# Two 512-column filler products behind each group pair of the state-space outputs, blocks 0 to 3

### What is the reference?

```python
_, _, h_re, h_im = lax.associative_scan(combine, (ar, ai, bu_re, bu_im), axis=1)
...
y = (jnp.einsum('gcp,blgp->blgc', c_re.astype(f32), h_re)
     - jnp.einsum('gcp,blgp->blgc', c_im.astype(f32), h_im)
     + d_skip.astype(f32) * u)
z = jax.nn.gelu(y)
zz = jnp.einsum('blgc,gce->blge', z, w_glu.astype(f32)) + b_glu.astype(f32)
out = zz[..., :SSM_GROUP] * jax.nn.sigmoid(zz[..., SSM_GROUP:])
```

### Which lines change?

A tile `fillr` of 128 x 512 in fp32r takes the place of the dead first buffer `Xn0` (2 KB a partition). ScalarE fills it once with a copy of `scT` behind the last state input. TensorE waits for it before the outputs. Then, in blocks 0 to 3 only, each of the 4 group pairs of a block is followed by two products of `fillr` with itself, 512 columns each, into PSUM bank 6, which holds nothing at that time. Their result is never read. That is 32 products in all; blocks 4 to 7 are as before.

```diff
+        fillr = at("fillr", [P, CW], W0 + 73728, F32R)
+
         def s_pe(e):
...
             e.wait_ge(S("S_ev"), NX)
+            e.wait_ge(S("fillr"), 1)
 
             def outputs(b):
...
                             if q == 3 and i == 1:
                                 mm.then_inc(S("y_acc"), 1)
+                    for _ in range(2 if b < 4 else 0):
+                        nc.tensor.matmul(ps[6][:, :], fillr[:, 0:P], fillr[:, :], start=True, stop=True)
...
             state_inputs(NX - 1)
+            nc.scalar.activation(fillr[:, :], scT[:, :, :].rearrange("p k i -> p (k i)"), ACT.Copy).then_inc(
+                S("fillr"), 1)
```

### Where does the old version spend its time?

One profiled execution on the slowest core, in us unless ns is written; L12 is line 12 of the kernel. 1 busy time (PEld: TensorE's weight loads), 2 busy tenths in 40 slices (PEclk: granted clock), 3 DMA queues, 4 the chain that ended last, 5 costly groups with the idle time before them and its releaser, 6 DMA issues.

```text
span 3205.3 us, 40818 instructions
## 1 busy us (share of the span) xinstructions
PE 2997.9 (94%) x16417; PEld 2287.8 (71%) x16417; DVE 1387.8 (43%) x2190; ACT 884.8 (28%) x1292; POOL 341.8 (11%) x297
## 2 busy tenths in 40 slices
PE   6999999878888888898899999999999999999997
PEld 2676667644755555786788888888888888888876
DVE  4332222448143343676333344434443344333568
ACT  2221112253242233344322122221222122221224
POOL 1100000170021110121100000000000000010110
PEclk8999999889698989999899999999999999999999
DMA  9756667347589999763222222222222222223352
GB/s 323 256 173 207 200 199 220 79 49 228 130 276 352 342 364 344 268 202 131 80 92 79 86 80 85 79 79 92 80 79 86 86 79 79 86 83 104 102 164 86
DMA packets 249904, 497.63 MB, mean 155 GB/s; under 512 B 48707, under 2 KB 59187, under 8 KB 247979
## 3 DMA queue, kind: packets, MB, share of 16 engines
q1 hardware_dynamic: 239188, 456.38, 44.2%
q0 software_dynamic: 10528, 38.64, 4.1%
HBM read 473.54 MB, written 21.37 MB: 154 GB/s over the span
## 4 chain that ended last, share of the span: by engine, by line
PE 54%; DVE 4%; issue 1%; ACT 1%; DMA 0%; DVEq 0%; ACTq 0%; SPq 0%
PE ps L328 8%; PE ps L329 8%; PE ps L330 8%; PE ps L323 7%; PE ps L325 7%; PE ps L324 7%; PE ps L333 4%; PE ps L332 4%; DMA raw<-in_w_down 0%; DVE xlo L2212 0%; DVE yt L2533 0%; DVE yt L2744 0%; DVE yt L2523 0%; DVE yt L2682 0%; DVE yt L2681 0%
## 5 line engine op out<-in xcount | busy, mean ns | idle before, releaser
L295 DVE TENSOR_TENSOR wlo<-raw,whi 128x1024 fp32r<-128x1024 f32 x361 | 452.1, 1254 | 858.1 <-ACT whi L290 857.8
L290 ACT ACTIVATE whi<-raw 128x1024 fp32r<-128x1024 f32 x361 | 380.9, 1056 | 1138.0 <-PE ps L333 1038.7
L323 PE MATMUL ps<-xhi,whi 128*128 128x512 f32 x1344 | 528.1, 393 | 4.9 <-DVE qT L2888 1.5
L325 PE MATMUL ps<-xhi,wlo 128*128 128x512 f32 x1344 | 524.0, 390 | 0.0
L324 PE MATMUL ps<-xlo,whi 128*128 128x512 f32 x1344 | 523.7, 390 | 0.0
L328 PE MATMUL ps<-whi,rhi 128*128 128x512 f32 x960 | 376.1, 392 | 5.3 <-DVE rsm L2668 3.9
L330 PE MATMUL ps<-wlo,rhi 128*128 128x512 f32 x960 | 374.4, 390 | 0.0
L329 PE MATMUL ps<-whi,rlo 128*128 128x512 f32 x960 | 374.3, 390 | 0.0
L323 PEld LDWEIGHTS ps<-xhi,whi 128*128 128x128 f32 x1344 | 252.8, 188 | 75.8 <-issue 21.1
L325 PEld LDWEIGHTS ps<-xhi,wlo 128*128 128x128 f32 x1344 | 252.7, 188 | 53.2
L324 PEld LDWEIGHTS ps<-xlo,whi 128*128 128x128 f32 x1344 | 253.0, 188 | 51.4
(11 more groups left out here) (562 smaller groups left out, 3703.2 us busy)
## 6 DMA issues: line engine op xcount, KB each, us to landing
pg<-in_cache_k SPq DMA_DIRECT2D x128, 512.0 KB, 8.1
pg<-in_cache_v SPq DMA_DIRECT2D x128, 512.0 KB, 5.6
raw<-in_w_up SPq DMA_DIRECT2D x128, 512.0 KB, 3.5
raw<-in_w_down SPq DMA_DIRECT2D x128, 512.0 KB, 3.5
adr<-in_w_ada SPq DMA_DIRECT2D x127, 512.0 KB, 5.9
raw<-in_w_in SPq DMA_DIRECT2D x64, 512.0 KB, 5.9
raw<-in_w_o SPq DMA_DIRECT2D x49, 512.0 KB, 4.8
ring<-in_w_ada SPq DMA_DIRECT2D x33, 512.0 KB, 7.2
```

Of the source, the lines that this page charges most:

```text
L290: nc.scalar.activation(whi[gl % NW][:, :, :], rawt(g)[:, :, :], ACT.Copy).then_inc(S("w_hi"), 1)
L295: nc.vector.tensor_tensor(wlo[gl % NW][:, :, :], rawt(g)[:, :, :], whi[gl % NW][:, :, :].bitcast(F32), ALU.subtract).then_inc(S("w_lo"), 1)
L323: nc.tensor.matmul(acc[:, :], hw[:, k2, n], hi[:, k, :], start=st, stop=False)
L325: mm = nc.tensor.matmul(acc[:, :], lw[:, k2, n], hi[:, k, :], start=False, stop=en)
```

### How long did it take before?

| what | value |
|---|---|
| median of 3 runs | 3212.46 us |
| profiled execution, its own time | 3207.07 us |
| its span | 3205.3 us |
| TensorE busy | 2997.9 us (94%) |
| VectorE busy | 1387.8 us (43%) |
| ScalarE busy | 884.8 us (28%) |
| first output product of block 0 | 801.06 us |
| first gate product | 843.93 us |
| last output product group of block 7 | 878.75 us |

### What was expected?

TensorE's pace at 1.2 GHz was taken to bound blocks 0 to 3. Slow pairs lose 1.5 us, faster pairs gain 6.9, small products 1.5: 7 us less, or 5 to 6 with a later rise, so 3206.5 us, range 3203 to 3228.

### What happened to the run time?

Run time stayed within half a per cent, up by 0.27%.

The change made the kernel a little slower: 3216.53 us (median of 10 runs, 3213.49 to 3223.36) against 3211.86 us (median of 10, 3201.09 to 3215.33). The ratio is 1.0027, 95% interval 1.0015 to 1.0039, so 4.8 to 12.5 us more. The profiled execution took 3213.49 us; its span is 3211.8 us.

A forecast was written before the change was run, and what follows sets the result against it.

The forecast's parts named there:

- Where the work is bound: Output products of blocks 0 to 3: TensorE's own pace at 1.2 GHz bounds them, so all added product time is paid.
- The rise of the clock: Blocks 0 to 3: fillers raise the clock some 5 us into block 0; pairs take 1.64 us, 7 us saved together.
- The other side: Blocks 0 to 3: mix too thin, clock stays 0.50, 16 pairs pay 14.5 us, 3227 us; chance of over 0.2% slower 0.39.
- TensorE is idle in it long enough for the clock to drop again: The 5.59 us wait for the gate inputs before the gates: it stays, the clock drops, nothing is gained in the gates.

### Why was the prediction wrong?

The main cause of the measured outcome: the 32 filler products ran at 1.2 GHz, 0.85 us for each two of them, on an engine that bounds this stretch, and they did not bring the clock back. The granted clock read 0.50 through blocks 0 to 3 with them as without them. A group pair went from 2.12 to 2.97 us, and the stretch from the first output product to the first transpose of a cached page, which opens the samples' attention, from 98.6 to 113.3 us. The kernel became 0.27% slower (0.15% to 0.39%). With the products taken out again, and the copy and the wait for it kept, the ratio to the kernel before was 0.9992 (0.9978 to 1.0005), so the cost is theirs.

- **Where the work is bound: right.** The forecast said that TensorE's own pace sets blocks 0 to 3, since the load of the gate inputs leaves when block 3 is done, and that what is added there is paid. The added 12.9 us up to that load are 15 pairs times 0.85 us.
- **The rise of the clock: wrong, and it is the step that failed.** "If the fillers raise the clock some 5 us into block 0" is the case that the forecast was built on, because 288-column gate products had raised it within some 4.5 us. From this came a pair of 1.64 us, 7 us saved, and 3206.5 us; the chances beside it leaned the other way, 0.39 for slower and 0.32 for faster. The 4.5 us was one trace's value: over the eight traces the clock rose 3.5 to 9.6 us after the first gate product, and in the kernel after the change 9.6 us after it. Beyond that, what raised the clock in the later runs was a row of large products with nothing small between them, and the change never makes one: behind each two fillers come twelve records of 72 columns. Four behind each pair did not raise it either (a pair of 3.83 us, 0.50 throughout). Eight did, right behind the first row. And the same 32 products as in the change, put as one row of eight in each block, raised it behind the first row: then the pairs took 1.19 us, and the stretch to the first gate product 36.2 us in place of 56.0. So it was neither the kind of product nor their number but the spreading, as far as one trace of each kernel shows.
- **The other side: right in mechanism, too dear.** The forecast named a clock that stays at 0.50 as the strongest way to slower, at 0.90 us a pair and 14.5 us in all, 3227 us. Two fillers cost 0.85 us, and the last pair's are hidden behind the load of the gate inputs, whose wait shrank from 5.59 to 4.67 us. That makes 12.9 us; the first gates added 2.0 us, as the clock rose only behind them. The traced stretch thus grew by 14.7 us, near the forecast, but the timed runs show only 4.8 to 12.5 us. What takes up the rest in the timed runs stays open: with a row of 16 ahead of block 0 the stretch also moved by more (12.3 us less, from 98.6 to 86.3) than the time (0.6 to 10.9 us less). The programs are the same up to the copy, and yet the first output product came anywhere from 795.4 to 806.2 us in the seven traces without a row of fillers ahead of it.
- **"TensorE is idle in it long enough for the clock to drop again": right.** The first eight records of gate products took 4.21 us after the change as before (2.21 us at the full clock), and still 3.7 to 4.2 us in the four kernels whose blocks had ended at the full clock and that wait 3.5 to 10 us for the gate inputs.

The Trainium skill, page "TensorE: Matmul & The Clock Gate", section "What's actually happening", says that a monitor sets the clock "based on how busy the PE has been recently", and that the high clock comes behind sustained activity. The trace asks for care with the word busy: the profile showed TensorE busy for all 5.00 us of each 5 from 800 to 845 us, weight loads and small products included, and the clock stayed at 0.50. The page "Perfetto Trace Analysis", section "Matmul Optimizations", asks that matmuls be executed "back-to-back in batches"; here twos and fours between small products were back to back and did not do it, rows of eight and more did.

### What carries over to other kernels?

A product added only to keep the clock up costs its full time at the low clock if it fails, so read the granted clock of the stretch, not the busy share, before and after. If fillers are to raise it at all, put them as one unbroken row ahead of or early in the slow stretch, best where TensorE stands idle: 16 in the idle ahead of the blocks gave 12.3 us in the traced stretch (0.2% in the timed runs, just clear of noise), while 32 spread in twos lost 14.7 us. Rows of eight inside the blocks took 7.6 us off the traced stretch, and the timed runs could not tell it from nothing (0.9992, 0.9976 to 1.0009). Ask also what the faster engine will wait for next: of the 16.5 us that the 16 gained in the blocks, 4.5 went into the wait for a load, which could leave only when SyncE had issued the stores and loads ahead of it, 4.7 us behind the end of block 3.

### What did the runs show of the hardware?

- TensorE stood at 1.2 GHz for 50 us (795.4 to 845.7 us) with no idle time in the profile, and for 64 us with four fillers behind each pair (796.9 to 861.3 us).
- More work took less time: with 128 fillers in rows of eight the stretch from the first output product to the first gate product was 56.9 us, with 64 in rows of four 68.5 us (one trace each).
- The 72-column products, which had not raised the clock in 37 us before the change, could hold it, but not surely. Behind a row of 16 ahead of block 0 they ran at the full clock for all 20.8 us of the four blocks; behind a row of 16 inside block 0 the clock fell after 8 us of them (a pair of 1.19 us before, 2.12 us after). Why one and not the other was not tried.
- The clock rises at no fixed point in the same work: before the change the first eight records of the gates took 4.21 us and the next eight 2.21 us, after it both took 4.21 us. Over the eight traces it rose 3.5 to 9.6 us after the first gate product.
- The clock can rise while TensorE is idle: in the kernel before it read 0.50 during 3.64 us of 512-column products (793.1 to 796.8 us), 1.00 in the idle from 797 to 800 us, and 0.50 again from 800.6 us, just ahead of block 0.
